# The delta rule's triangular inverse: five of its levels in packed 32x32 blocks, with transposes on VectorE

## The chip, the cores and the metric

One core of a Trainium2 chip runs the whole program. The metric is the device time of one execution in microseconds (us). Beside the plain runs one execution was profiled; views of its trace give starts from the start of its span.

## The reference

The program is a network of several blocks over 256 context and 256 latent tokens; only the chunked delta rule of the first block matters here. Per direction (forward, backward), head (4) and chunk of 64 tokens it needs the inverse of a unit lower triangular 64x64 matrix:

```python
def gdn_chunked(q, k, v, g, beta, s0):
    ...                                   # chunks of cs = 64 tokens
    decay = jnp.exp(jnp.where(tri_incl, diff, -jnp.inf))
    kb = kc * bc[..., None]
    vb = vc * bc[..., None]
    a_mat = jnp.where(tri_strict, jnp.einsum('nbhid,nbhjd->nbhij', kb, kc) * decay, 0.0)
    eye = jnp.eye(cs, dtype=jnp.float32)
    t_mat = lax.linalg.triangular_solve(eye + a_mat, jnp.broadcast_to(eye, a_mat.shape),
                                        left_side=True, lower=True, unit_diagonal=True)
    u = jnp.einsum('nbhij,nbhjd->nbhid', t_mat, vb)
    w = jnp.einsum('nbhij,nbhjd->nbhid', t_mat, kb * jnp.exp(gcum)[..., None])
    ...                                   # attn, then a scan over the chunks with u and w
```

## The kernel before

The engines' programs are written out by hand and synchronised by semaphores; every engine takes its instructions in the order in which they are written. The delta rule is computed twice, for the context (`st` = 0, "the first stream") and then for the latent tokens (`st` = 1, "the second stream"). Each stream has 256 tokens: two tiles of 128 tokens, each in two directions, so four **quarters** q. The kernel joins two chunks of 64 to 128 tokens, and inverts the 128x128 triangular matrix of each quarter for four heads at once. Partitions are tokens; a head has its own columns.

The inverse goes by doubling. `LEVELS` lists 28 **steps** k, seven levels of four quarters: step k works on level k // 4 and quarter k % 4. A level joins inverted blocks of size s to blocks of size 2s (s = 1, 2, 4, 8, 16, 32 and, in the seventh, 64):

- GpSimd (POOL) multiplies the matrix of the quarter, `a_halves` (AT, the two diagonal 64x64 halves), by a mask that leaves the blocks of this level: `lev_ct` (CT), L1646.
- TensorE (PE), `first_product(k)`: CT times the transposed inverse TT, into PSUM (L1011). In the first level the inverse is still the identity and both products with the identity are only transposes (L1002, L1003); in the seventh the cross block `a_cross` (AX) takes CT's place (L1015).
- ScalarE (ACT) copies this product to `lev_m` (M1), L1989.
- PE, `second_product(k)`: the inverse times M1 and, in a second matmul, the transpose of that (L1028, L1029), so that the inverse (TH) and its transpose (TT, both in `inv_t_u`) are both to hand. Step k's second product stands after step k+1's first.
- VectorE (DVE) subtracts both results from `inv_t_u` in one instruction of 512 columns (L2639).

All matmuls are float32 on 64x64 tiles of the 128x128 array: a first product has 8 (for each head two tiles), a second product 16 (for each head all four tiles), the seventh level 4 and 4 on one tile. In the end ACT copies the halves into `inv_u` (TU, L1997), DVE writes the seventh level's block there (L2645), and PE multiplies TU with values and keys (L1058, L1060; "the u and w products"), which the scan over the chunks needs.

Other work is woven into the steps by number k: `TURNS` puts eight 128x128 transposes of keys and values (L916, L918) behind steps 3 and 8 in the first stream and 16 and 20 in the second, which ACT (L1941, four copies of 128 columns a time) and DVE (L2565, two instructions of 512 columns a time) scale in the two steps that follow. In the first stream `spatial_gate` adds four transposes (L931) at each of the steps 12 to 15, their copies on ACT (L1949), and later squares and a square root on ACT (L1955, L1958); DVE's mean (L2573) at step 17 stands between them. In the second stream `spatial_products` adds four 128x128 matmuls (L945) at steps 4 to 7, and `first_outputs` the sums and the spread of a norm (L952, L959). Ahead of the inverse of a stream DVE computes AT and AX in `triangles` (L2503 to L2510), and GpSimd multiplies the queries by their decay, `decayed` (L1631).

Of the kernel before, what the change touches and what calls it, by code (L numbers as in the profile page):

```python
# [51 lines left out]
GDN_TABLES = [("cum", 2 * P), ("neg", 2 * P), ("eye", 64), ("lev", 12 * 64)]  # L52
# [66 lines left out]
def tables():  # L119
# [6 lines left out]
    jh, ih = j % 64, np.arange(64)[None, :]  # L126
    for d in range(2):
        for s in (1, 2, 4, 8, 16, 32):
            pair = (jh // (2 * s)) == (ih // (2 * s))
            lo, hi = (jh // s) % 2, (ih // s) % 2  # L130
            lev.append(pair & ((lo == 0) & (hi == 1) if d == 0 else (lo == 1) & (hi == 0)))
    gdn = np.concatenate([c.astype(f) for c in cum] + [np.where(c, 0, NEG).astype(f) for c in cum] + [(jh == ih).astype(f)]
                         + [m.astype(f) for m in lev], axis=1)
# [166 lines left out]
def two_blocks_kernel(nc, x_in, mem_in, a_head, a_stream, cond_rows, w_stream, cols, gdn_tables, late_tables, ident, ws_t, bs_row, ln_rows, w_uk, w_uv, out):  # L300
# [4 lines left out]
    with ctx:  # L305
# [40 lines left out]
        A32 = place("act", [P, T2])  # L346
# [10 lines left out]
        CT = place("lev_ct", [P, 2, HEADS, 64])  # L357
        M1 = place("lev_m1", [P, 2, HEADS, 64])
# [3 lines left out]
        DT = place("decay", [P, 2, HEADS, P])  # L362
        ER = place("exp_cum", [P, 2, HEADS, P])
# [40 lines left out]
        TTH = place("inv_t_u", [P, 2, 4, HEADS, 64])  # L404
        TT, TH = TTH[:, 0, :, :, :], TTH[:, 1, :, :, :]
# [124 lines left out]
        def sem(name):  # L530
# [24 lines left out]
                 "gv_t gv_vb gv_k u_zero lv_ct lv_m lv_m1 lv_x lv_tu lv_tc uw_ready u_out w_out on_sq on_ss on_root on_std on_bc on_n on_y on_hi y_b "  # L555
# [117 lines left out]
        def pair_of(i):  # L673

            return BKS[:, i:i + 2, 0:4 * 64].rearrange("p s (h j) -> p s h j", h=HEADS)

        def first_pair(st, k):

            if st == 0 or k % 2:
                return pair_of(2 if st else 2 + 2 * (k % 2))  # L680
            return PLS[:, :, 0:4 * 64].rearrange("p s (h j) -> p s h j", h=HEADS)
# [6 lines left out]
        NSTEP = len(LEVELS)  # L688
        block = ctx.enter_context(nc.Block())

        @block.tensor
        def _(pe):
# [277 lines left out]
            for st in range(2):  # L970
# [11 lines left out]
                pe.wait_ge(G["gb_at"], 7 if st else 4)  # L982
                pe.wait_ge(G["gb_e"], 14 if st else 8)


                def first_product(k):
                    lev, q = LEVELS[k]
                    b, at = k % 2, NSTEP * st
                    if lev < NLEV - 1:
                        pe.wait_ge(G["lv_ct"], (NSTEP - 4) * st + k + 1)  # L990
                    if k == 1:
                        pe.wait_ge(G["gb_ax"], 6 if st else 4)
                    if st and k == 4:
                        pe.wait_ge(G["gb_at"], 8)
                        pe.wait_ge(G["gb_e"], 16)
                    if lev == 0:
                        if k >= 2:
                            pe.wait_ge(G["lv_tu"], at + k - 1)
                        pair = first_pair(st, k)
                        for h in range(HEADS):  # L1000
                            for x, y in (HALVES, HALVES[::-1]):
                                mm(pair[x, 0, h, :], CT[x, b, h, :], ID[x, x], start=True, stop=True)  # L1002
                                last = mm(pair[y, 1, h, :], ID[x, x], CT[x, b, h, :], start=True, stop=True)  # L1003
                    else:

                        out_ = BK[k % 2][:, 0:4 * 64].rearrange("p (h j) -> p h j", h=HEADS)
                        pe.wait_ge(G["lv_tu"], at + (k - 1 if k < 6 else k - 3))
                        for h in range(HEADS):
                            if lev < NLEV - 1:
                                for x, y in (HALVES, HALVES[::-1]):  # L1010
                                    last = mm(out_[y, h, :], CT[x, b, h, :], TT[x, q, h, :], start=True, stop=True)  # L1011
                            else:
                                pe.wait_ge(G["gb_ax"], 4 * st + q + 1)
                                x = first_half(q)
                                last = mm(out_[x, h, :], AX[x, q // 2, h, :], TT[x, q, h, :], start=True, stop=True)  # L1015
                    last.then_inc(G["lv_m"], 1)

                def second_product(k):
                    lev, q = LEVELS[k]
                    b, at = k % 2, NSTEP * st  # L1020
                    pe.wait_ge(G["lv_m1"], (NSTEP - 4) * st + k - 3)
                    if k >= 6:
                        pe.wait_ge(G["lv_tu"], at + k - 1)
                    pair = pair_of(2 + 2 * b)
                    if lev < NLEV - 1:
                        for h in range(HEADS):
                            for x, y in (HALVES, HALVES[::-1]):
                                mm(pair[x, 0, h, :], TH[y, q, h, :], M1[y, b, h, :], start=True, stop=True)  # L1028
                                last = mm(pair[y, 1, h, :], M1[y, b, h, :], TH[y, q, h, :], start=True, stop=True)  # L1029
                    else:  # L1030
                        x = first_half(q)
# [1998 lines left out]
```

## Time and profile before

| | us |
|---|---|
| median of 3 runs (1611.73 to 1615.68) | 1612.52 |
| the profiled execution's own time | 1612.91 |
| its span, first to last instruction | 1610.9 |

The profiled execution is 0.4 us above the median of the runs; 2.0 us of it lie outside the span. The mean granted clock of TensorE over the span is 0.978 of full speed.

### The profile page before, as it was taken

The page shows a single profiled execution, that of the slowest core. Times are in us where ns is not written, and L with a number is a line of the kernel's source. Part 1 is how long each engine was busy: PE and PEld are TensorE (multiplying, and loading weights), DVE is VectorE, ACT ScalarE, POOL GpSimd, SP SyncE. Part 2 cuts the span into 40 slices and gives each one's busy share as a digit, 9 for nine tenths or more (in the row PEclk, how much of TensorE's full clock was granted, in tenths as well). Part 3 has the DMA queues.
Part 4 walks back from the last instruction along what each step waited for, and adds up shares of the span by engine and source line. Part 5 has one row for each costly group of instructions (what it writes and reads, how often), then busy time and mean ns, then how long its engine had stood idle before and what let it go on. Part 6 is the DMA issues. An engine that isn't in the chain of part 4 may idle for free.

```text
span 1610.9 us, 31037 instructions
## 1 busy us (share of the span) xinstructions
PE 1530.0 (95%) x11614; PEld 1360.3 (84%) x11614; DVE 1130.3 (70%) x1875; ACT 793.4 (49%) x1433; POOL 113.4 (7%) x134
## 2 busy tenths in 40 slices
PE   7999988899899999999899999999999889999998
PEld 6788877797688888878786799999998669999997
DVE  7986866544899888888645478875675756577653
ACT  4545562423545445322555567765435445666542
POOL 0000242412000000010000000001000001000000
PEclk9999998999899999999899999999999999999999
DMA  9355410003344454565431046566544214255552
GB/s 373 109 187 180 171 43 1 4 1 105 118 170 158 166 171 168 190 222 201 165 107 53 22 148 188 185 192 211 178 158 131 92 53 158 92 185 189 185 184 91
DMA packets 62878, 229.75 MB, mean 143 GB/s; under 512 B 6849, under 2 KB 8129, under 8 KB 62401
## 3 DMA queue, kind: packets, MB, share of 16 engines
q1 hardware_dynamic: 61616, 222.65, 41.0%
q0 software_dynamic: 1168, 5.80, 1.0%
q8 instruction: 65, 1.06, 0.3%
q14 instruction: 29, 0.23, 0.0%
HBM read 227.38 MB, written 1.05 MB: 142 GB/s over the span
## 4 chain that ended last, share of the span: by engine, by line
PE 83%; DVE 9%; ACT 4%; issue 3%; DMA 0%; DVEq 0%; POOL 0%; ACTq 0%; SPq 0%; POOLq 0%
PE proj L696 23%; PE proj L698 22%; PE proj L697 22%; DVE w_low L2304 1%; ACT w_high L1754 1%; PE bank L750 1%; PE bank L1011 1%; PE bank L1058 1%; PE bank L1028 1%; PE bank L758 1%; DVE mod_products L2408 1%; PE bank L1247 1%; PE proj L1232 1%; PE bank L1060 0%; PE proj L1233 0%
## 5 line engine op out<-in xcount | busy, mean ns | idle before, releaser
L696 PE MATMUL proj<-h_high,w_high 128*128 128x256 f32 (+1 forms) x1760 | 575.0, 327 | 14.8 <-DVE h_low L2338 6.4
L698 PE MATMUL proj<-h_high,w_low 128*128 128x256 f32 (+1 forms) x1760 | 564.5, 321 | 0.0
L697 PE MATMUL proj<-h_low,w_high 128*128 128x256 f32 (+1 forms) x1760 | 562.6, 320 | 0.0
L2304 DVE TENSOR_TENSOR w_low<-w_raw,w_high 128x1024 fp32r<-128x1024 f32 x320 | 390.3, 1224 | 140.7 <-ACT w_high L1754 139.5
L1754 ACT ACTIVATE w_high<-w_raw 128x1024 fp32r<-128x1024 f32 x320 | 335.2, 1053 | 234.2 <-PE proj L698 230.8
L696 PEld LDWEIGHTS proj<-h_high,w_high 128*128 128x128 f32 x1760 | 333.8, 190 | 47.2 <-issue 13.4
L698 PEld LDWEIGHTS proj<-h_high,w_low 128*128 128x128 f32 x1760 | 334.0, 190 | 26.5
L697 PEld LDWEIGHTS proj<-h_low,w_high 128*128 128x128 f32 x1760 | 333.5, 189 | 25.0
L696 PE MATMUL proj<-act_high,w_high 128*128 128x256 f32 (+1 forms) x608 | 190.6, 313 | 0.4 <-DVE w_low L2304 0.3
L698 PE MATMUL proj<-act_high,w_low 128*128 128x256 f32 (+1 forms) x608 | 189.8, 312 | 0.0
L697 PE MATMUL proj<-act_low,w_high 128*128 128x256 f32 (+1 forms) x608 | 189.2, 311 | 0.0
L696 PEld LDWEIGHTS proj<-act_high,w_high 128*128 128x128 f32 x608 | 114.1, 188 | 9.9 <-DVE w_low L2304 3.1
L698 PEld LDWEIGHTS proj<-act_high,w_low 128*128 128x128 f32 x608 | 114.3, 188 | 7.2
L697 PEld LDWEIGHTS proj<-act_low,w_high 128*128 128x128 f32 x608 | 113.8, 187 | 7.3
L2476 DVE SCALAR_TENSOR_TENSOR a_ring<-a_ring,cond_rows 128x1024 f32<-128x1024 f32 x80 | 103.0, 1287 | 0.0
L2476 DVE SCALAR_TENSOR_TENSOR mod_products<-a_ring,cond_rows 128x1024 f32<-128x1024 f32 x80 | 97.4, 1218 | 7.0 <-DMA a_ring<-a_stream 7.0
L1841 ACT ACTIVATE conv_in<-proj 128x512 f32<-128x512 f32 (+1 forms) x98 | 48.7, 497 | 108.3 <-PE proj L698 105.3
L1617 POOL TENSOR_TENSOR tmp<-tmp 128x256 f32<-128x256 f32 (+1 forms) x35 | 34.0, 978 | 733.7 <-ACT tmp L1770 555.2
L2381 DVE SCALAR_TENSOR_TENSOR conv_mid<-conv_in,cols_sb,conv_mid 128x512 f32<-128x512 f32 (+1 forms) x100 | 63.1, 631 | 28.0 <-ACT conv_mid L1842 27.9
L2383 DVE SCALAR_TENSOR_TENSOR conv_mid<-conv_in,cols_sb,conv_mid 128x512 f32<-128x512 f32 (+1 forms) x100 | 63.4, 634 | 12.6 <-DVE conv_mid L2381 5.0
L1842 ACT ACTIVATE conv_mid<-proj,cols_sb 128x512 f32<-128x512 f32 (+1 forms) x98 | 57.4, 586 | 0.0
L2397 DVE SCALAR_TENSOR_TENSOR x<-proj,mod,x 128x256 f32 (+1 forms) x48 | 21.7, 479 | 44.2 <-PE proj L698 44.2
(434 smaller groups left out, 1954.2 us busy)
## 6 DMA issues: line engine op xcount, KB each, us to landing
w_raw<-w_stream SPq DMA_DIRECT2D x322, 512.0 KB, 3.4
a_ring<-a_stream SPq DMA_DIRECT2D x80, 512.0 KB, 4.0
a_rows<-a_stream SPq DMA_DIRECT2D x8, 512.0 KB, 12.3
a_cols<-a_head SPq DMA_DIRECT2D x4, 1024.0 KB, 13.6
x<-x_in SPq DMA_DIRECT2D x1, 2048.0 KB, 8.7
late_tab<-late_tables POOLq DMA_DIRECT2D x1, 1408.0 KB, 6.7
cond_rows<-cond_rows POOLq DMA_DIRECT2D x1, 1024.0 KB, 5.0
x<-mem_in POOLq DMA_DIRECT2D x1, 1024.0 KB, 5.9
```

The costliest lines, as they stand in the source:

```text
L696: mm(out_, wh, xh, start=first, stop=False)
L697: mm(out_, wh, xl, start=False, stop=False)
L698: return mm(out_, wl, xh, start=False, stop=last)
L1617: nc.gpsimd.tensor_tensor(squares(name, 0), squares(name, 0), squares(name, k), ALU.add).then_inc(n_early, 1)
L1754: f(wh(n), RAW[:, n % 4, :], ACT.Copy).then_inc(w_high, 1)
L1841: f(XP[:, k % 2, 0:n, 1:SEQ + 1], first_bank(t)[:, 0:width].rearrange("p (s t) -> p s t", s=n), ACT.Copy)
L1842: f(C1[:, k % 2, 0:width], first_bank(t)[:, 0:width], ACT.Identity, scale=C[:, ds(taps + 3 * k + 1 + 3 * per * it, 1)]).then_inc(tile_out, 1)
L2304: v.tensor_tensor(wl(n), RAW[:, n % 4, :], wh(n), ALU.subtract).then_inc(w_low, 1)
L2381: v.scalar_tensor_tensor(o, XP[:, k % 2, 0:n, 0:SEQ], C[:, ds(taps + 3 * k + 3 * per * it, 1)], o, ALU.mult, ALU.add).then_inc(conv_mid, 1)
L2383: v.scalar_tensor_tensor(o, XP[:, k % 2, 0:n, 2:SEQ + 2], C[:, ds(taps + 3 * k + 2 + 3 * per * it, 1)], o, ALU.mult, ALU.add).then_inc(con ...
L2397: last = v.scalar_tensor_tensor(o, y, g, o, ALU.mult, ALU.add)
L2476: v.scalar_tensor_tensor(o, w, 1.0, cond[:, s, :], ALU.mult, ALU.mult, accum_out=MODF[:, ds(2 * (A_FIRST + j) + s + 2 * off, 1)]).then_inc ...
```

## The change

The inverse of the first six levels is no longer kept as 64x64 halves in two forms. Its four 32x32 diagonal blocks stand one above the other in 128 partitions and 32 columns a head (128 columns for four heads): T32 the transposed inverse, U32 the inverse. What else:

- **Ahead of the levels** GpSimd packs the diagonal 32x32 blocks of AT, per quarter: a multiplication by `own` (128x256), an addition of the two halves (128x128) into `conv_in`, and the first level's mask (128x128). All four quarters are packed before GpSimd goes on.
- **First level**: no product on PE. DVE subtracts the masked blocks from the identity (`first_blocks`) and transposes the result by its own 32x32 block transpose.
- **Second to fifth level**: first and second product have 16 matmuls each, on the four diagonal 32x32 tiles, 32 columns; the copy M1, the mask and DVE's subtraction have 128 columns. DVE then transposes the new T32 into U32 (`turned`), one step later.
- **Sixth level** (steps 20 to 23): joins 32x32 blocks to 64x64 halves, with 8 and 16 matmuls on 32x32 tiles. ACT copies T32's blocks to T64, GpSimd spreads U32's blocks over TU by a multiplication of 128x512, and DVE writes three blocks of 32x128 a step.
- **Seventh level**: as before, on 64x64 tiles, from T64 and TU.
- GpSimd fills T64 with zeros (128x1024) in both streams, ahead of the second level's masks; before, it filled TU in two halves in the first stream, in the middle of the levels.
- CT and M1 have four buffers instead of two, and the second products four banks. The tables have 1056 columns instead of 1344.

```diff
+            def masked(st, k):
+                lev, q = LEVELS[k]
+                if k >= 8:
+                    pool.wait_ge(G["lv_m"], PRODUCTS * st + k - 7)
+                elif k >= 4:
+                    pool.wait_ge(G["lv_i"], 8 * st + 2 * q + 2)
+                mask = gtab("lev", 5 * (q % 2) + lev, 32).unsqueeze(1).to_broadcast([P, HEADS, 32])
+                nc.gpsimd.tensor_tensor(CT[:, k % 4, :, :], a32(q), mask, ALU.mult).then_inc(G["lv_ct"], 1)
+
             for q in range(4):
                 decayed(0, q)
             for st in range(2):
                 if st:
                     decayed(1, 0)
+                for q in range(4):
+                    pool.wait_ge(G["gb_at"], 4 * st + q + 1)
...
+                    nc.gpsimd.tensor_tensor(AM2[:, q % 2, :, :], AT[:, q, :, :], own, ALU.mult).then_inc(G["lv_a"], 1)
+                    pool.wait_ge(G["lv_a"], 8 * st + 2 * q + 1)
+                    nc.gpsimd.tensor_tensor(a32(q), AM2[:, q % 2, :, 0:32], AM2[:, q % 2, :, 32:64], ALU.add).then_inc(G["lv_a"], 1)
+                    pool.wait_ge(G["lv_a"], 8 * st + 2 * q + 2)
+                    masked(st, q)
+                    if st and q == 0:
+                        decayed(1, 1)
                 for k, (lev, q) in enumerate(LEVELS):
...
+                    if 4 <= k < MASKS:
+                        masked(st, k)
+                    if k == 2:
...
+                        nc.gpsimd.memset(T64[:], 0.0).then_inc(G["u_zero"], 1)
+                    if lev == 5:
+                        pool.wait_ge(G["lv_u"], UPDATES * st + k - 7)
...
+                        last = nc.gpsimd.tensor_tensor(TU[:, q, :, :].rearrange("p h (g j) -> p h g j", g=4), blocks, diag, ALU.mult)
+                        last.then_inc(G["lv_d"], 1)
+                    if st and k in (4, 6):
+                        decayed(1, k // 2)
...
@@ tensor @@
                 def first_product(k):
                     lev, q = LEVELS[k]
...
+                    if k >= 6:
+                        pe.wait_ge(G["lv_m1"], PRODUCTS * st + k - 5)
+                    if lev < 6:
+                        done32(k - 4)
+                    out_ = first_bank_of(k)
+                    if lev < 5:
+                        pe.wait_ge(G["lv_ct"], MASKS * st + k + 1)
                         for h in range(HEADS):
+                            for x in BLOCKS:
+                                last = mm(out_[x, h, :], CT[x, k % 4, h, :], T32[x, q, h, :], start=True, stop=True)
...
                 def second_product(k):
                     lev, q = LEVELS[k]
+                    pe.wait_ge(G["lv_m1"], PRODUCTS * st + k - 3)
+                    if 1 < lev < 6:
+                        pe.wait_ge(G["lv_u"], UPDATES * st + k - 7)
+                    new = second_bank_of(k)
+                    if lev < 5:
                         for h in range(HEADS):
+                            for x in BLOCKS:
+                                last = mm(new[x, h, :], U32[x, q, h, :], M1[x, k % 4, h, :], start=True, stop=True)
...
@@ scalar @@
+                    if 20 <= k < 24:
...
+                        for g in (2 * (q % 2), 2 * (q % 2) + 1):
+                            last = f(T64[BLOCKS[g], q, :, within(g)], T32[BLOCKS[g], q, :, :], ACT.Copy)
...
@@ vector @@
+            def first_blocks(st, q):
+
+                eye = gtab("eye", 0, 32).unsqueeze(1).to_broadcast([P, HEADS, 32])
+                dve.wait_ge(G["lv_ct"], MASKS * st + q + 1)
+                v.tensor_tensor(U32[:, q, :, :], eye, CT[:, q, :, :], ALU.subtract).then_inc(G["lv_i"], 1)
+                dve.wait_ge(G["lv_i"], 8 * st + 2 * q + 1)
+                v.transpose(T32[:, q, :, :].rearrange("p h j -> p (h j)"), U32[:, q, :, :].rearrange("p h j -> p (h j)")).then_inc(G["lv_i"], 1)
+
+            def turned(st, k):
+
+                q = k % 4
+                dve.wait_ge(G["lv_t"], UPDATES * st + k - 3)
+                v.transpose(U32[:, q, :, :].rearrange("p h j -> p (h j)"), T32[:, q, :, :].rearrange("p h j -> p (h j)")).then_inc(G["lv_u"], 1)
...
                     decays(1, 2)
                     decays(1, 3)
+                    first_blocks(1, 0)
                     triangles(1, 2)
+                    first_blocks(1, 1)
                     triangles(1, 3)
                 for k, (lev, q) in enumerate(LEVELS):
...
+                    if k in ((2,) if st else (0, 1, 2)):
+                        first_blocks(st, k)
+                    if k >= 4:
+                        dve.wait_ge(G["lv_x"], PRODUCTS * st + k - 3)
+                    new = second_bank_of(k)
+                    if 1 <= lev < 5:
+                        v.tensor_tensor(T32[:, q, :, :], T32[:, q, :, :], new, ALU.subtract).then_inc(G["lv_t"], 1)
+                    if k == 4:
+                        first_blocks(st, 3)
+                    if 5 <= k <= 20:
+                        turned(st, k - 1)
```

The order of the engines' instructions moves at three places. GpSimd, from the last `decayed` of the first stream (the `qkv` row) to its second level; first before:

```order
L1631 TENSOR_TENSOR qkv<-qkv,exp_cum 128x4x128 [waits gb_k,gb_q,gb_e]
L1646 TENSOR_TENSOR lev_ct<-a_halves,gdn_tab 128x256 [waits lv_m,gb_at] x4
L1646 TENSOR_TENSOR lev_ct<-a_halves,gdn_tab 128x256 [waits lv_m] x5
L1651 MEMSET inv_u 128x1024 [waits m_acc]
L1653 DMA ln_rows_sb<-ln_rows 128x1024 [waits gb_q]
```

The same place in the changed kernel (three of the twelve packing rows stand once for each quarter; `inv_t_107` is T64):

```order
L1660 TENSOR_TENSOR qkv<-qkv,exp_cum 128x4x128 [waits gb_k,gb_q,gb_e]
L1681 TENSOR_TENSOR a_masked<-a_halves,gdn_tab 128x256 [waits gb_at]
L1683 TENSOR_TENSOR conv_in<-a_masked 128x128 [waits lv_a]
L1669 TENSOR_TENSOR lev_ct<-conv_in,gdn_tab 128x128 [waits lv_a]
...
L1697 MEMSET inv_t_107 128x1024 [waits m_acc]
L1669 TENSOR_TENSOR lev_ct<-conv_in,gdn_tab 128x128 [waits lv_i] x4
L1669 TENSOR_TENSOR lev_ct<-conv_in,gdn_tab 128x128 [waits lv_m]
```

Twelve packing instructions and the fill with zeros now stand between `decayed` and the first mask that a product on PE waits for.

TensorE, first stream, from the transposes of step 3 on, before (ahead of these rows stand the 64 matmuls of the first level, L1002 and L1003):

```order
L916 MATMUL proj<-ident_sb,qkv 128x128 [waits gb_e]
L916 MATMUL proj<-ident_sb,qkv 128x128 x3
L918 MATMUL proj<-ident_sb,qkv 128x128 x4
L1011 MATMUL bank<-inv_t_u,lev_ct 64x64 [waits lv_tu,lv_ct]
L1011 MATMUL bank<-inv_t_u,lev_ct 64x64 x7
```

And in the changed kernel, where these transposes come straight behind the projection's last tile (`inv_t_105` is T32, `inv_u_106` U32):

```order
L940 MATMUL proj<-ident_sb,qkv 128x128 [waits gb_e,tile_out]
L940 MATMUL proj<-ident_sb,qkv 128x128 x3
L942 MATMUL proj<-ident_sb,qkv 128x128 x4
L1028 MATMUL bank<-inv_t_105,lev_ct 32x32 [waits lv_ct,lv_i,gb_e]
L1028 MATMUL bank<-inv_t_105,lev_ct 32x32 x15
L1052 MATMUL bank<-lev_m_75,inv_u_106 32x32 [waits lv_m1]
L1052 MATMUL bank<-lev_m_75,inv_u_106 32x32 x15
```

The first level has left PE, and a product is 16 matmuls of 32x32.

VectorE, second stream, from the decays of the last quarter to the end of its triangles, before:

```order
L2495 SCALAR_TENSOR_TENSOR decay<-bank,log_cols,gdn_tab 128x128 x3
L2503 TENSOR_TENSOR attn_t<-bank,decay 128x512 [waits gb_k,gb_e]
L2504 TENSOR_TENSOR decay<-decay,proj 128x512
L2507 TENSOR_TENSOR a_halves<-bank,decay 64x256 [waits dve_step]
L2507 TENSOR_TENSOR a_halves<-bank,decay 64x256
L2510 TENSOR_TENSOR a_cross<-bank,decay 64x256
```

And after:

```order
L2554 SCALAR_TENSOR_TENSOR decay<-bank,log_cols,gdn_tab 128x128 x3
L2612 TENSOR_TENSOR inv_u_106<-gdn_tab,lev_ct 128x128 [waits lv_ct]
L2614 STREAM_TRANSPOSE inv_t_105<-inv_u_106 128x128 [waits lv_i]
L2562 TENSOR_TENSOR attn_t<-bank,decay 128x512 [waits gb_k,gb_e]
L2563 TENSOR_TENSOR decay<-decay,proj 128x512
L2566 TENSOR_TENSOR a_halves<-bank,decay 64x256 [waits dve_step]
L2566 TENSOR_TENSOR a_halves<-bank,decay 64x256
L2569 TENSOR_TENSOR a_cross<-bank,decay 64x256
L2612 TENSOR_TENSOR inv_u_106<-gdn_tab,lev_ct 128x128 [waits lv_ct]
L2614 STREAM_TRANSPOSE inv_t_105<-inv_u_106 128x128 [waits lv_i]
```

Two pairs of `first_blocks` now stand ahead of the triangles of the third and of the fourth quarter.

## Rows read from the trace of the kernel before

**Rows 1.** The page's first part: busy us (share of the span) xinstructions; its chain.

```profile
PE 1530.0 (95%) x11614; PEld 1360.3 (84%) x11614; DVE 1130.3 (70%) x1875; ACT 793.4 (49%) x1433; POOL 113.4 (7%) x134
PE 83%; DVE 9%; ACT 4%; issue 3%; DMA 0%; DVEq 0%; POOL 0%; ACTq 0%; SPq 0%; POOLq 0%
```

**Rows 2.** Timeline, GpSimd: start, duration, instruction [idle before it, what ended that].

```profile
193.48 1.30 POOL L1631 TENSOR_TENSOR qkv<-qkv,exp_cum 128x512 f32<-128x512 f32 x1 [6.78 <-ACT exp_cum L1911]
194.74 1.41 POOL L1646 TENSOR_TENSOR lev_ct<-a_halves,gdn_tab 128x256 f32<-128x256 f32 x2
202.96 0.95 POOL L1651 MEMSET inv_u<- 128x1024 f32 x1
276.32 0.72 POOL L1646 TENSOR_TENSOR lev_ct<-a_halves,gdn_tab 128x256 f32<-128x256 f32 x1 [0.96 <-DVE a_halves L2507]
```

**Rows 3.** Timeline, TensorE, first stream (xN: records, two a matmul, one a transpose).

```profile
199.34 0.60 PE L918 MATMUL proj<-ident_sb,qkv 128*128 128x128 f32 x4
199.87 1.15 PE L1011 MATMUL bank<-inv_t_u,lev_ct 64*64 64x64 f32 x32
...
214.43 0.62 PE L1011 MATMUL bank<-inv_t_u,lev_ct 64*64 64x64 f32 x14
...
216.09 0.62 PE L1011 MATMUL bank<-inv_t_u,lev_ct 64*64 64x64 f32 x14
```

**Rows 4.** Timeline, ScalarE, first stream.

```profile
215.16 0.38 ACT L1989 ACTIVATE lev_m<-bank 128x256 f32<-128x256 f32 x1 [2.52 <-PE bank L1011]
215.44 0.59 ACT L1949 ACTIVATE uv<-proj 128x512 f32<-128x512 f32 x1
230.50 0.84 ACT L1997 ACTIVATE inv_u<-inv_t_u 64x256 f32<-64x256 f32 x2
```

**Rows 5.** Timeline, VectorE, both streams.

```profile
201.80 0.69 DVE L2639 TENSOR_TENSOR inv_t_u<-inv_t_u,bank 128x512 f32<-128x512 f32 x1 [1.76 <-PE bank L1029]
209.09 0.69 DVE L2639 TENSOR_TENSOR inv_t_u<-inv_t_u,bank 128x512 f32<-128x512 f32 x1 [0.30 <-PE bank L1029]
211.84 0.69 DVE L2639 TENSOR_TENSOR inv_t_u<-inv_t_u,bank 128x512 f32<-128x512 f32 x1 [0.86 <-PE bank L1029]
212.44 1.28 DVE L2565 TENSOR_TENSOR k_decay<-proj,factors 128x512 f32<-128x512 f32 x2
224.18 0.65 DVE L2573 TENSOR_SCALAR small<-small 128x4 f32<-128x4 f32 x1
237.46 0.43 DVE L2645 TENSOR_SCALAR inv_u<-bank 64x256 f32<-64x256 f32 x1
275.38 0.86 DVE L2507 TENSOR_TENSOR a_halves<-bank,decay 64x256 f32<-64x256 f32 x2
323.71 0.43 DVE L2645 TENSOR_SCALAR inv_u<-bank 64x256 f32<-64x256 f32 x1 [0.68 <-PE bank L1033]
```

**Rows 6.** Chain that ended last, second stream: start, us, what.

```profile
279.47 1.12 PE bank L1011 x16
280.60 1.59 PE proj L945 x8
...
283.26 1.09 PE proj L945 x8
...
285.43 1.09 PE proj L945 x8
...
290.70 0.47 PE bank L1011 x16
...
298.14 2.05 PE proj L959 x16
```

**Rows 7.** Stages of 4 us: busy PE, PEld, DVE, ACT, POOL; PE's clock, DMA share, GB/s.

```profile
222.00:226.00 4.00, 2.12 (x95) 1.90 (x87) 2.13 (x4) 1.52 (x5) 2.18 (x3) 1.00 0.01 4
234.00:238.00 4.00, 2.79 (x37) 2.21 (x35) 2.15 (x6) 3.39 (x7) 0.52 (x1) 0.90 0.00 0
318.00:322.00 4.00, 3.88 (x65) 3.74 (x58) 2.10 (x5) 3.20 (x8) 0.00 (x0) 0.64 0.02 4
```

More of the change, by code:

```diff
@@ L345, in two_blocks_kernel @@
         SG = place("silu_g", [P, T2])
-        A32 = place("act", [P, T2])
+        AG = place("act", [P, T2])
         cursor[0] = after_tmp
@@ L362, in two_blocks_kernel @@
         DT = place("decay", [P, 2, HEADS, P])
+        cursor[0] = masked_at
+        AM2 = place("a_masked", [P, 2, HEADS, 64])
+        cursor[0] = decay_at + 2 * HEADS * P * 4
         ER = place("exp_cum", [P, 2, HEADS, P])
@@ L403, in two_blocks_kernel @@
         cursor[0] = inverse_at
-        TTH = place("inv_t_u", [P, 2, 4, HEADS, 64])
-        TT, TH = TTH[:, 0, :, :, :], TTH[:, 1, :, :, :]
+        T32 = place("inv_t32", [P, 4, HEADS, 32])
+        U32 = place("inv_u32", [P, 4, HEADS, 32])
+        T64 = place("inv_t64", [P, 4, HEADS, 64])
         TU = place("inv_u", [P, 4, HEADS, P])
@@ L671, in last_half, with within, a32, m64 @@
             return HALVES[1 - q % 2]
[L673 to L681, printed above, removed]
+        BLOCKS = [slice(32 * g, 32 * g + 32) for g in range(4)]
+        def within(g):
+            return slice(32 * (g % 2), 32 * (g % 2) + 32)
+        def a32(q):
+            return XP[:, q // 2, 0, 1 + q % 2 * P:1 + (q % 2 + 1) * P].rearrange("p (h j) -> p h j", h=HEADS)
+        def m64(b):
+            return XP[:, b, 1, 1:SEQ + 1].rearrange("p (h j) -> p h j", h=HEADS)
+        def merged(a, d):
+            return (2 * a, 2 * a + 1) if d == 0 else (2 * a + 1, 2 * a)
+        def first_bank_of(k, w=32):
+            return BK[k % 2][:, 0:HEADS * w].rearrange("p (h j) -> p h j", h=HEADS)
+        def second_bank_of(k, w=32):
+            return BK[2 + k % 4][:, 0:HEADS * w].rearrange("p (h j) -> p h j", h=HEADS)
         TURNS = [(3, 8), (16, 20)]
@@ L981, in _, with done32 @@
                     rows(1, 3)
[L982 to L983 removed]
+                def done32(k):
+                    if k < 4:
+                        pe.wait_ge(G["lv_i"], 8 * st + 2 * k + 2)
+                    else:
+                        pe.wait_ge(G["lv_t"], UPDATES * st + k - 3)
                 def first_product(k):
                     lev, q = LEVELS[k]
[L988 to L999, printed above, removed]
[L1000 to L1007 removed]
@@ new lines, in first_product @@
+                    if k == 4:
+                        pe.wait_ge(G["gb_e"], 8 * st + 8)
+                    if k >= 6:
[5 more added lines that the diff above has]
+                        pe.wait_ge(G["lv_ct"], MASKS * st + k + 1)
+                        for h in range(HEADS):
+                            for x in BLOCKS:
+                                last = mm(out_[x, h, :], CT[x, k % 4, h, :], T32[x, q, h, :], start=True, stop=True)
+                    elif lev == 5:
+                        for h in range(HEADS):
+                            for a in range(2):
+                                r, s = merged(a, q % 2)
+                                last = mm(out_[BLOCKS[s], h, :], AT[BLOCKS[r], q, h, within(s)], T32[BLOCKS[r], q, h, :], start=True, stop=True)
+                    else:
+                        pe.wait_ge(G["gb_ax"], 4 * st + q + 1)
+                        pe.wait_ge(G["lv_tc"], 4 * st + q + 1)
+                        pe.wait_ge(G["lv_s"], 4 * st + q + 1)
+                        x, y = first_half(q), last_half(q)
@@ L1008, in first_product @@
                         for h in range(HEADS):
[L1009 to L1015, printed above, removed]
+                            last = mm(first_bank_of(k, 64)[y, h, :], AX[x, q // 2, h, :], T64[x, q, h, :], start=True, stop=True)
@@ new lines, in _ @@
+                    if 5 <= k <= 20:
+                        turned(st, k - 1)
+                    if lev == 5:
+                        dve.wait_ge(G["u_zero"], st + 1)
+                        dve.wait_ge(G["lv_d"], 4 * st + q + 1)
+                        for a in range(2):
+                            r, s = merged(a, q % 2)
+                            last = v.tensor_scalar(TU[BLOCKS[r], q, :, BLOCKS[s]], new[BLOCKS[r], :, :], -1.0, None, ALU.mult)
+                            if a == q % 2:
+                                last = v.tensor_scalar(T64[BLOCKS[s], q, :, within(r)], new[BLOCKS[s], :, :], -1.0, None, ALU.mult)
+                        last.then_inc(G["lv_s"], 1)
```

123 lines of the change are left out of this document (56 added, 67 removed).

## The prediction

> **What bounds the kernel now.** I read the page's first part and the chain first. TensorE is busy for 95% of the span and makes 83% of the chain, VectorE 9%, ScalarE 4%, GpSimd 0% [rows 1]; the rest of the program is dense matmuls that the change doesn't touch. So the question is only when the u and w products of each stream can start. The stages show the DMA engines at 0.00 to 0.02 during the levels [rows 7]: no transfer can take up what the levels gain or lose, and I pass it to the end one to one. Next I read the engines' timelines through the two inverses. The first runs from GpSimd's first mask at 194.74 [rows 2] to VectorE's last block, 237.46 + 0.43 = 237.89; the second ends at 323.71 + 0.43 = 324.14 [rows 5]. In both, the same work is bound by different engines in turn, so I cut each into four stretches. The sum is made against the profiled execution, 1612.91, which is 0.4 above the median of the runs shown. About 0.3% (4.8 us) is what a measurement of this kernel can tell from no change.
>
> **Prices.** GpSimd: 128x256 takes 1.41 / 2 = 0.705, 128x512 1.30 [rows 2]; 512 columns less 256 leave 0.60, so 128 columns should take about 0.705 - 0.30 = 0.41 (no less than 0.35, half of 256 columns; no more than 0.705). From the end of VectorE's a_halves, 275.38 + 0.86 = 276.24, to the mask at 276.32 [rows 2, 5] is 0.08; a hand-over within GpSimd I take at 0.1 (0.03 to 0.2). VectorE: 512 columns take 0.69 alone, and 0.60 from start to start (211.84 to 212.44); 64x256 takes 0.43 [rows 5]. So 128 columns cost about 0.29. No transpose by VectorE is in the trace: nearest is that subtraction, so 0.29 too, between 0.17 and 0.69. A step's subtraction and transpose take 0.58 where the one instruction took 0.61: VectorE gains nothing. ScalarE: 128x256 takes 0.38 and 128x512 0.59 [rows 4], so 128 columns 0.27; T64's two copies 0.55 instead of 0.84.
>
> TensorE: a 64x64 product of 8 matmuls streams for 0.47 at full clock [rows 6], each matmul sharing the array with one neighbour. A 32x32 product has 16 matmuls of half the columns, four side by side: 0.21 to 0.23, if time goes by columns; the upper bound is 0.47, as now. At half clock these are 0.43 to 0.47. The first M1 copy starts 0.73 after its product (214.43 to 215.16) [rows 3, 4], so 0.26 lies behind the stream; I leave that.
>
> **The clock** decides which of the two prices counts. At 222 to 226 TensorE is busy for only 2.12 of 4 us and the granted clock stays 1.00 (2.4 GHz): there the products use two and four 64x64 tiles. It falls in the seventh level: 0.90 at 234 to 238 with 2.79 us busy, 0.64 at 318 to 322 with 3.88 us busy [rows 7]. That level uses one 64x64 tile, a quarter of the array. What the engine did before it fell was thus work on a quarter of the array, both times. It comes back after dense work: the first four 128x128 products of `spatial_products` take 1.59, the second four 1.09 [rows 6]. The new levels run on four 32x32 tiles, a quarter of the array again, and TensorE waits ahead of them for GpSimd (below). I therefore take half clock (1.2 GHz) for most of the new levels, full clock around the 128x128 transposes and products. The Trainium skill (TensorE: Matmul & The Clock Gate, Part 1) says that the throttled state is the default and activity releases it; the falling rows agree with this, and by it TensorE's levels would start slow after the wait for GpSimd.
>
> **First stream** (full clock / half clock, us against before):
> - Start. GpSimd's last `decayed` ends at 193.48 + 1.30, its next instruction starts at 194.74 [rows 2]. Then it packs four quarters, each 0.705 + 0.41 + 0.41 and two hand-overs, 1.73: 6.9; then 0.95 for the zeros [rows 2] (in their old place no product waited for them), 0.41 for the mask, about 0.15 to reach TensorE. The first product starts at 203.15, where the second level started at 199.87 [rows 3]: **+3.3 / +3.3**. The first level's products had stood here; with them gone TensorE merely waits.
> - To the end of the keys' scaling, 212.44 + 1.28 = 213.72 [rows 5]. VectorE binds. The first update came 1.93 after the first product (199.87 to 201.80) [rows 3, 5]; now 1.35 (-0.6). Two waits of 0.30 and 0.86 for TensorE [rows 5] go (-1.15); shorter steps give -0.5, the fourth quarter's `first_blocks` takes 0.58: **-1.7**. At half clock the first update is 0.5 later, and the second turn of eight transposes, two groups of 0.5 to 0.6 [rows 3], lasts 1.1 longer while VectorE waits: **-0.1**.
> - To the mean at 224.18. Four steps of 1.66 (214.43 to 216.09) [rows 3] hold four transposes (0.6) and two products (0.94): with 0.46 for the products 1.15, four times -0.5, and -0.6 from the shorter steps behind: **-2.6**. ScalarE fits in (0.27 + 0.59 + 0.2). At half clock two such steps take 1.2 + 0.86 = 2.06 until the transposes have lifted the clock (+0.4 each, then -0.5 each), and -0.6: **-0.8**.
> - To 237.89. Squares, a root and copies on ScalarE bind; M1 and T64 copies save some 0.11 and 0.29 a step, 1.2 in four steps of the sixth level, of which VectorE's three writes and GpSimd's spread of 128x512 (1.30, as `decayed`) take back half: **-0.6**. At half clock the seventh level's products and the sixth's are longer: four of 0.47: +2.0, **+1.4**.
>
> **Between** the streams nothing moves: the u and w products start at half clock before (0.64 in their approach) as after.
>
> **Second stream**:
> - Start. Behind a_halves, 276.24, GpSimd has 0.08 + 1.73 + 0.95 + 0.41 + 0.15 to do; the two early `first_blocks` pairs push a_halves back by 1.2. First product 280.75, before 279.47 [rows 6]: **+1.3 / +1.3**.
> - Four steps of 2.17 (283.26 to 285.43), of which 1.09 are products of 128x128 [rows 6]; now 1.7, but a `decayed` of 1.27 stands between the first masks and takes back part of -1.9, and these dense products keep the clock up: **-1.3 / -1.3**.
> - To the end of the spread at 298.14 + 2.05 = 300.19 [rows 6] ScalarE's squares and root and the sums bind: **-0.2**; if the clock has fallen by then, the spread takes 4.1: **+2.0**.
> - To 324.14: 14 steps with two products, each 0.47 [rows 6], lose 0.48: 6.7, of which VectorE (0.58 a step and 1.21 for every scaling) leaves half: **-3.4**. At half clock the products last 0.94 again: **-0.3**.
>
> Sums: full clock -1.6 - 3.6 = -5.2, 1607.7; half clock +3.8 + 1.7 = +5.5, 1618.4. Less 0.4 for the median: 1607.3 and 1618.0.
>
> **The rivals.**
> - *The clock holds* (ends on the other side): 1607.3. For it: TensorE kept 1.00 at 2.12 us busy in four [rows 7]. Against it: the quarter array of the seventh level. It decides where half of the 10.7 us between the sums is reached, so with full clock in half of the levels the time is that of before.
> - *A 32-column matmul costs as much as a 64-column one*: the products keep 0.47 at full clock. The gains of -0.6 at the first update, -2.0 in the transposing steps and about 2.2 of the second stream go: -5.2 + 4.8 = -0.4, 1612. Nothing in the rows has fewer than 64 columns on a small tile. The Trainium skill (TensorEngine Tiling (Array Packing), Instruction Overhead) has a fixed cost of some 60 cycles a matmul, which speaks for this rival; no run here shows it yet.
> - *GpSimd and the transposes are dearer*: 128x128 at 0.705 and hand-overs of 0.2 make a packed quarter 2.5 and the mask 0.705, +3.5 in the first stream and +1.1 in the second, 1622.6 on top of half clock; with the transposes at 0.69 VectorE binds everywhere and about 2 more come, 1625.
> - *The change removes nothing*, as masks and copies bind: with each stretch but the two starts at 0 it is +4.6, 1617; not told from the forecast by time alone, only by the clock.
>
> **How the numbers follow.** Half clock 0.45, clock holds 0.25, dear columns 0.12, dear GpSimd 0.18. Half clock, 1618, is the likeliest, itself between 1614 and 1622. Faster than 1607.7 is half of the second case and a bit: 0.18. Within 0.3% (1607.7 to 1617.3): the other half, dear columns, and a part of the first: 0.36. Slower: 0.46. The range reaches from the second case, 1606, to the dear GpSimd, 1625.
>
> **What would show it.** TensorE's first 32x32 product at about 203.2 and 280.8, with GpSimd busy from 194.7 until then. Granted clock near 0.5 in the stages from 203 to 214 and from 302 to 320 (the rival: 1.00). A first product from its start to its end 0.43 at half clock, 0.23 at full. The first u and w products at about 241.7 and 330 (clock held: 236 and 319). VectorE's transposes at 0.29. The prediction is wrong if GpSimd's 128x128 instructions aren't near 0.41, if four 32x32 tiles keep the clock, or if waits between small instructions that no row shows set the steps.

## The result, and the profile after

The changed kernel takes 1626.82 us (median of 4 runs, 1625.83 to 1628.24) where the kernel before takes 1612.12 in the same runs: the ratio is 1.0087, with an interval of 1.0070 to 1.0105, so 14.7 us slower. The forecast was 1618, the range 1606 to 1625: the sign was right, the size was not. The profiled execution has a span of 1624.0 (before 1610.9, so 13.1 more).

In the changed kernel L1028 is the first product and L1052 the second on 32x32 tiles (second to fifth level), L1033, L1057 and L1058 are those of the sixth level, L1087 is the first of the u and w products, and `inv_t` and `inv_u` stand for T32 and U32 (T64 and TU where they are wider). Where the time went, stretch by stretch of the prediction (starts from both traces; what a stretch added is worked out as the difference of two shifts):

| up to | before | after | added here | forecast |
|---|---|---|---|---|
| first product, first stream | 199.87 | 203.31 | +3.4 | +3.3 |
| end of the keys' scaling | 213.72 | 219.14 | +2.0 | -0.1 |
| the mean | 224.18 | 230.20 | +0.6 | -0.8 |
| first u product | 237.94 | 247.62 | +3.7 | +1.4 |
| first product, second stream | 279.47 | 290.55 | +1.4 | +1.3 |
| end of the spread | 300.19 | 315.12 | +3.9 | +0.7 |
| first u product | 324.19 | 338.62 | -0.5 | -0.3 |

The sum is 14.4 up to there; the spans differ by 13.1, so 1.3 us of it come back later in the program, which was not followed up.

The start is as forecast. GpSimd, first stream (start, duration, instruction), which answers to [rows 2]:

```profile
194.86 0.73 POOL L1681 TENSOR_TENSOR a_masked<-a_halves,gdn_tab 128x256 f32<-128x256 f32 x1
195.66 0.46 POOL L1683 TENSOR_TENSOR conv_in<-a_masked 128x128 f32<-128x128 f32 x1
196.20 0.45 POOL L1669 TENSOR_TENSOR lev_ct<-conv_in,gdn_tab 128x128 f32<-128x128 f32 x1
196.61 0.72 POOL L1681 TENSOR_TENSOR a_masked<-a_halves,gdn_tab 128x256 f32<-128x256 f32 x1
...
201.81 0.95 POOL L1697 MEMSET inv_t<- 128x1024 f32 x1
```

A quarter is packed in 196.61 - 194.86 = 1.75 us (forecast 1.73), 128x128 takes 0.45, and a hand-over 0.07 to 0.08. In the first stream the clock is also as forecast. Stages of 4 us (busy PE, PEld, DVE, ACT, POOL; PE's clock, DMA share, GB/s), against [rows 7]:

```profile
202.00:206.00 4.00, 2.58 (x160) 2.38 (x160) 0.90 (x4) 1.99 (x9) 2.00 (x5) 0.50 0.02 4
218.00:222.00 4.00, 2.96 (x90) 2.46 (x83) 2.03 (x6) 1.02 (x4) 0.83 (x2) 0.50 0.00 0
230.00:234.00 4.00, 1.74 (x118) 1.74 (x120) 0.84 (x5) 1.87 (x7) 1.30 (x2) 0.50 0.00 0
298.00:302.00 4.00, 2.71 (x167) 2.37 (x167) 2.54 (x8) 1.39 (x3) 3.77 (x6) 1.00 0.01 4
306.00:310.00 4.00, 3.62 (x167) 3.47 (x166) 1.02 (x4) 2.00 (x5) 1.17 (x3) 0.50 0.02 4
```

Half clock holds from 202 to 222 and again from 230, and the stage at 298 shows full clock behind the dense products of the second stream. There half clock was forecast from 302 to 320; it read 0.50 from 306 to 314, but 0.89 and 1.00 in the two stages from 314 to 322. But look at the busy times: from 230 to 234 every engine is busy for less than half of the stage. At half clock a bound engine should be full. So something else is waited for. TensorE's timeline, first stream, against [rows 3]:

```profile
212.95 0.25 PE L1028 MATMUL bank<-inv_t,lev_ct 32*32 32x32 f32 x1 [1.03 <-issue]
213.07 0.65 PE L1052 MATMUL bank<-lev_m,inv_u 32*32 32x32 f32 x32
213.50 0.66 PE L1028 MATMUL bank<-inv_t,lev_ct 32*32 32x32 f32 x32
...
216.63 0.26 PE L1028 MATMUL bank<-inv_t,lev_ct 32*32 32x32 f32 x2 [1.64 <-issue]
...
228.38 0.23 PE L1028 MATMUL bank<-inv_t,lev_ct 32*32 32x32 f32 x4 [1.55 <-issue]
...
232.26 0.28 PE L1028 MATMUL bank<-inv_t,lev_ct 32*32 32x32 f32 x4 [2.39 <-issue]
```

A product follows the last at 0.43 (213.07 to 213.50), as forecast for half clock; at full clock it is 0.27 (295.35 to 295.62), a little above the 0.21 to 0.23 taken. Yet TensorE stops for 1.0 to 2.4 us, in the middle of a product (the row at 212.95 is a product's last record), and what ends the stop is "issue": nothing that the profile shows. What TensorE waited for in the levels of the first stream (line, what for: us in total, times, longest), of the changed kernel:

```profile
PE bank L1028 <- issue: 7.3, 5, 2.4
PE bank L1028 <- POOL lev_ct L1669: 6.6, 2, 6.2
PE bank L1057 <- issue: 1.8, 1, 1.8
...
PE bank L1052 <- issue: 0.7, 1, 0.7
```

and of the kernel before:

```profile
PE bank L1028 <- ACT lev_m L1989: 2.5, 2, 1.4
PE bank L1011 <- issue: 1.5, 1, 1.5
...
PE bank L1028 <- issue: 0.8, 1, 0.8
```

The stops sum to 9.8 us after and 2.3 before. The second stream has one of 2.72 at 303.67 and two more of 1.7 in all, where before had one of 0.9. So 7.5 and 3.5 us of the 14.7 are stops. Where one stop follows the other, 125 to 127 records lie between them. Before each the trace's list of transfers has one of 16,384 bytes on an instruction queue (start, size, duration):

```
210.64 16384 B 0.95     TensorE goes on at 212.95
214.19 16384 B 0.91     TensorE goes on at 216.63
225.99 16384 B 0.98     TensorE goes on at 228.38
229.61 16384 B 1.27     TensorE goes on at 232.26
234.03 16384 B 0.96     TensorE goes on at 236.18
```

From the end of a transfer to the end of the stop it is 1.2 to 1.5 us, and the next transfer starts 1.2 to 1.8 us after a stop ended: one stop follows the other by 3.7 to 3.9 us (212.95 to 216.63, 228.38 to 232.26 to 236.18). The stops of the kernel before end in the same way: a transfer at 207.99 took 1.51, and TensorE went on at 210.84, 1.3 us after its end.

### The profile page after: what moved, and what is told of

It reads as the page before. It is cut to its first block, busy times and chain, and to the rows that moved or that the text cites. A ratio compares the mean times of both kernels' runs of the same rounds, so it can differ in the third digit from the quotient of the medians.

```text
span 1624.0 us, 31631 instructions
## 1 busy us (share of the span) xinstructions
PE 1525.3 (94%) x11870; PEld 1356.2 (84%) x11870; DVE 1127.0 (69%) x1931; ACT 787.7 (49%) x1433; POOL 117.2 (7%) x150
## 4 chain that ended last, share of the span: by engine, by line
PE 72%; DVE 5%; ACT 3%; issue 2%; DVEq 0%; ACTq 0%; POOL 0%
PE proj L720 20%; PE proj L721 20%; PE proj L722 20%; DVE w_low L2363 1%; ACT w_high L1809 1%; PE bank L774 1%; PE bank L782 1%; PE bank L1276 1%; PE proj L1261 1%; PE proj L1263 0%; PE proj L1262 0%; DVE scores L2933 0%; DVE pair_small L2934 0%; PE bank L1357 0%; PE bank L1350 0%
## 5 line engine op out<-in xcount | busy, mean ns | idle before, releaser
L720 PE MATMUL proj<-h_high,w_high 128*128 128x256 f32 (+1 forms) x1760 | 575.0, 327 | 14.4 <-DVE h_low L2397 6.4
```

The costliest lines, as they stand in the source:

```text
L720: mm(out_, wh, xh, start=first, stop=False)
```

## Experiments

Two theories stood against each other: **I**, TensorE waits for its own instructions, of which the change makes more in less time; **C**, the half clock is what costs.

**e1: the same columns, a quarter of the instructions.**

```diff
-                        for h in range(HEADS):
-                            for x in BLOCKS:
-                                last = mm(out_[x, h, :], CT[x, k % 4, h, :], T32[x, q, h, :], start=True, stop=True)
+                        for x in BLOCKS:
+                            last = mm(out_[x, :, :], CT[x, k % 4, 0, :], T32[x, q, :, :], start=True, stop=True)
```

(and so in the second product)

> The changed kernel, but in the second to fifth level a product has 4 matmuls of 128 columns (one per 32x32 tile, with the first head's weights for all four heads) instead of 16 of 32 columns: the same columns on the same tiles, a quarter of TensorE's instructions; three heads of four get wrong products there. Theory I (instruction supply): in the changed kernel TensorE stops for 0.7 to 2.7 us about every 128 matmul records, with no wait that the profile shows, until 1.3 us after the end of a 16 KB transfer on the instruction queue; these stops sum to some 9.7 us in the first stream and 4 us in the second. Here 768 of some 1380 records per stream go, so the stops go: 1613 to 1617 us, with the clock still at half. Theory C (half clock is the cause): the same columns at the same clock take the same time: 1625 to 1628.

Measured: 1613.66 us (before 1611.93 in these runs; ratio 1.0014, 1.0005 to 1.0022). By the ratios (1.0087 - 1.0014) x 1612 = 11.8 us come back, as theory I said; by C none would. What TensorE waited for in the first stream names no "issue" any more:

```profile
PE bank L1027 <- POOL lev_ct L1667: 6.6, 2, 6.2
PE bank L1055 <- ACT lev_m L2044: 3.5, 3, 2.4
PE bank L1050 <- ACT lev_m L2044: 2.3, 3, 1.3
```

And the clock was still at half in much of it, as two stages show:

```profile
202.00:206.00 4.00, 2.53 (x40) 1.25 (x40) 0.86 (x4) 1.94 (x9) 2.02 (x4) 0.50 0.00 0
218.00:222.00 4.00, 4.00 (x41) 2.49 (x41) 0.92 (x4) 1.60 (x7) 0.82 (x2) 0.51 0.01 4
```

From the first product (203.35) to the first u product (240.25) it takes 36.9 us, in the changed kernel 44.3, before 38.1. A product itself has not become cheaper: it still takes 0.43 at half clock (218.82 to 219.25), with 8 records instead of 32. So a fixed cost of a matmul isn't what came back.

**e2: full clock, the same products.**

```diff
+                    if k == 4:
+                        pe.wait_ge(G["gb_e"], 8 * st + 8)
+                        pe.wait_ge(G["gb_ax"], 4 * st + 4)
+                        for i in range(3 if st else 6):
+                            mm(BK[1][:], ID[:], GTAB[:, 0:512], start=True, stop=True)
...
+                        mm(BK[k % 2][:, 256:512], ID[:], GTAB[:, 0:256], start=True, stop=True)
```

> The changed kernel with dense matmuls of no use: six of 128x512 (three in the second stream) while TensorE waits for GpSimd ahead of the levels, and one of 128x256 ahead of each first product of the second to fifth level, all on columns of a bank that nobody reads. Theory C: the granted clock stays at 1.00, and most of the 10.7 us between the sums at full and at half clock come back, less some of the 0.45 us of each added matmul: 1614 to 1620. Theory I: the clock goes up, the instructions don't come sooner, the stops get longer by what the products get shorter: 1624 to 1632.

Measured: 1630.38 us (ratio 1.0119, 1.0099 to 1.0139). The stages behind the start of the levels have full clock:

```profile
206.00:210.00 4.00, 3.48 (x197) 2.54 (x196) 3.24 (x9) 2.26 (x10) 2.34 (x5) 1.00 0.10 20
210.00:214.00 4.00, 3.01 (x88) 2.19 (x83) 2.26 (x6) 0.38 (x2) 2.51 (x5) 1.00 0.84 273
214.00:218.00 4.00, 2.63 (x126) 1.92 (x126) 2.19 (x6) 2.62 (x10) 0.90 (x2) 1.00 0.30 112
```

and the stops stay, 8.7 us in the first stream:

```profile
PE bank L1029 <- issue: 3.5, 4, 1.5
PE bank L1053 <- issue: 2.9, 2, 1.8
PE bank L1034 <- issue: 2.3, 1, 2.3
```

(the lines have moved by one). From 218 to 230 the clock fell once more (0.50 at its lowest); in the second stream it read 1.00 from 298 to 326. At full clock two stops are 4.1 us apart (214.05 to 218.18, 126 records), no less than the 3.7 to 3.9 at half clock. Full clock over most of the levels gives nothing back here; what the added matmuls cost is in the time, though, and was not measured by itself.

**e4: the same columns, twice the instructions.**

```diff
-                                last = mm(out_[x, h, :], CT[x, k % 4, h, :], T32[x, q, h, :], start=True, stop=True)
+                                for c in (slice(0, 16), slice(16, 32)):
+                                    last = mm(out_[x, h, c], CT[x, k % 4, h, :], T32[x, q, h, c], start=True, stop=True)
```

> The changed kernel with each 32-column matmul of the second to fifth level cut into two of 16 columns: the same columns, twice the instructions in these levels (1024 more records per stream). Theory I: one more 16 KB transfer of some 3.65 us for each 128 records, so 8 x 3.65 = 29 us per stream, 1680 us in all. Theory C, with time going by columns: 1627. A fixed cost per matmul, which doubles 0.86 us of products in each of 16 steps a stream: about 1654.

Measured: 1682.43 us (ratio 1.0444, 1.0424 to 1.0465), 2 us from theory I; the dear matmul is 28 us off, C 55. The page counts TensorE's records and the transfers of the instruction queue (queue, kind: packets, MB, share). The changed kernel, e4 and e1, in this order:

```profile
PE 1525.3 (94%) x11870; PEld 1356.2 (84%) x11870; DVE 1127.0 (69%) x1931; ACT 787.7 (49%) x1433; POOL 117.2 (7%) x150
...
q8 instruction: 67, 1.10, 0.3%
```

```profile
PE 1564.9 (93%) x13918; PEld 1393.1 (83%) x13918; DVE 1127.8 (67%) x1931; ACT 788.8 (47%) x1433; POOL 116.6 (7%) x150
...
q8 instruction: 83, 1.36, 0.3%
```

```profile
PE 1515.3 (94%) x10334; PEld 1339.5 (83%) x10334; DVE 1126.7 (70%) x1931; ACT 786.9 (49%) x1433; POOL 116.8 (7%) x150
...
q8 instruction: 55, 0.90, 0.2%
```

2048 records more are 16 packets more, 1536 fewer are 12 fewer: one packet of 16 KB for 128 records in both cases, which makes 64 bytes for a weight load or a matmul. The 16 packets more cost (1.0444 - 1.0087) x 1612 = 57.5 us, 3.6 us each. In the first stream of e4 the stops keep this pace throughout: 15 blocks of 128 records pass from 208.83 to 263.21, 3.63 us each. In the second stream some 6 us have another cause: from 316.51 to 331.24 TensorE runs without a stop, at half clock where the changed kernel came to full clock and with products twice as long, and takes 14.7 us instead of 8.4. The Trainium skill (Runtime: NRT & Kernel Launch, Instruction fetch mechanics) has the same blocks of 16 KiB and 256 instructions and calls their cost mostly hidden; the size agrees, but here, where 128 records are done in less than 3.6 us, it isn't hidden, and the measurement decides.

**v1: fewer instructions with no work left out.** It keeps the kernel before and its 64x64 halves. As the inverses of the first five levels fill 32x32 diagonal blocks only, VectorE's block transpose of 128x256 gives TH out of TT, and the second matmul of every pair goes.

```diff
-                        for h in range(HEADS):
-                            for x, y in (HALVES, HALVES[::-1]):
-                                mm(pair[x, 0, h, :], TH[y, q, h, :], M1[y, b, h, :], start=True, stop=True)
-                                last = mm(pair[y, 1, h, :], M1[y, b, h, :], TH[y, q, h, :], start=True, stop=True)
+                        if lev < 5:
+                            new = BK[2 + k % 4][:, 0:4 * 64].rearrange("p (h j) -> p h j", h=HEADS)
+                            for h in range(HEADS):
+                                for x in HALVES:
+                                    last = mm(new[x, h, :], TH[x, q, h, :], M1[x, b, h, :], start=True, stop=True)
...
+                    if 5 <= k <= 20:
+                        p = (k - 1) % 4
+                        dve.wait_ge(G["lv_tu"], NSTEP * st + k)
+                        v.transpose(TH[:, p, :, :].rearrange("p h j -> p (h j)"), TT[:, p, :, :].rearrange("p h j -> p (h j)")).then_inc(G["lv_u"], 1)
```

> The kernel before with 64x64 halves, in which VectorE's 32x32 block transpose of 128x256 gives the second form of the inverse in the first five levels: the first level leaves TensorE, and a second product of the second to fifth level has 8 matmuls instead of 16, on the two diagonal 64x64 tiles (the sixth level's 16 stand on these two tiles as well); no packing by GpSimd. Theory I: some 860 matmul records per stream instead of 1240 to 1290, three transfers fewer, and no start delayed: 1600 to 1608. Theory C: products stream as long as before, the clock holds as long as two tiles of 64x64 hold it, and VectorE's step grows from 0.61 to some 0.85: 1610 to 1616.

Measured: 1611.78 us (ratio 0.9999, 0.9989 to 1.0008): theory I's 1600 to 1608 is missed, and the kernel is as fast as before, not faster. No stop is left, and 768 records are gone (10846 against 11614 [rows 1]). Two things take up the gain. The start is delayed after all: TensorE waits 2.6 us for GpSimd's mask, and its first product starts at 201.29 instead of 199.87. From there to the first u product it takes 37.1 us instead of 38.1. And products cost what they did, as TensorE's timeline shows among the transposes of `spatial_gate`:

```profile
217.07 0.66 PE L931 MATMUL proj<-ident_sb,uv 128*128 128x128 f32 x4
217.65 0.68 PE L1002 MATMUL bank<-inv_t_u,lev_ct 64*64 64x64 f32 x16
218.17 0.63 PE L1025 MATMUL bank<-lev_m,inv_t_u 64*64 64x64 f32 x16
218.73 0.66 PE L931 MATMUL proj<-ident_sb,uv 128*128 128x128 f32 x4
```

A step is again 1.66 (217.07 to 218.73): a second product of 8 matmuls on two tiles streams as long as one of 16 on four tiles did. Of the variants that compute the whole result it alone is not slower than the kernel before.

**e5: few instructions and full clock**, the edits of e1 and e2 in one kernel.

> The few instructions of e1 (a quarter of the matmuls in the second to fifth level, wrong weights for three heads) together with the dense matmuls of e2. With the supply out of the way this prices the clock. If half clock costs what the prediction's sums had (10.7 us between half and full), e1's 1613.7 falls to 1604 to 1608, some of the added matmuls paid for; if VectorE, ScalarE and GpSimd set the steps once the instructions come, 1611 to 1616.

Measured: 1616.77 us (ratio 1.0026, 1.0017 to 1.0035), 3 us above e1 by the medians, 2 by the ratios, and just over the second forecast. The stages read 1.00 up to the sixth level, and no time comes back. But the added matmuls lie on TensorE's path: one takes 0.60 from its start to the product's (204.69 to 205.29), and TensorE was busy for all of the time from 210 to 214 and from 218 to 226. From the first product to the first u product it takes 36.9 us, as in e1. So what the half clock costs without the stops stays open: in the first stream full clock gave back about what these matmuls took, over both streams less.

**e6: the kernel before with few instructions.**

```diff
+                        if lev < NLEV - 1:
+                            for x, y in (HALVES, HALVES[::-1]):
+                                last = mm(out_[y, :, :], CT[x, b, 0, :], TT[x, q, :, :], start=True, stop=True)
...
+                        for x, y in (HALVES, HALVES[::-1]):
+                            mm(pair[x, 0, :, :], TH[y, q, 0, :], M1[y, b, :, :], start=True, stop=True)
+                            last = mm(pair[y, 1, :, :], M1[y, b, 0, :], TH[y, q, :, :], start=True, stop=True)
```

> The kernel before, in the second to sixth level with 6 matmuls of 256 columns a step instead of 24 of 64 (one head's weights for all heads, wrong products): the same columns on the same tiles, 720 matmul records fewer of some 1240 per stream. Theory I: the kernel before too stops for its instructions in places (1.6 us at 210.8, 0.9 at 223.1, 1.0 at 309.1, with no wait that the profile shows); these go: 1607 to 1610. If it is not bound by them: 1611 to 1613.

Measured: 1608.76 us against 1612.71 (ratio 0.9970, 0.9960 to 0.9981): 4 us, as theory I said, and no wait for "issue" is left. The kernel before already lost about that much to its instructions.

**e7: the start made 0.95 us earlier.**

```diff
-                    if k == 2:
+                    if k == 7:
```

(the step at which GpSimd fills T64 with zeros)

> The changed kernel with the zeros of T64 (0.95 us on GpSimd) behind the masks of the second level instead of ahead of them. If the late start is paid in full, 0.95 us in each stream come back: 1624.5 to 1625.5. If the stops for instructions take it up (TensorE starts earlier and waits longer), nothing: 1626 to 1628.

Measured: 1626.53 us (ratio 1.0071, 1.0058 to 1.0085); by the ratios it is 2.6 us below the changed kernel, but the intervals overlap, so time alone doesn't decide. The traces, of one execution each, say more. From the transposes ahead of the levels to the first product and to the first u product, in the changed kernel and then in e7:

```profile
195.99 0.66 PE L940 MATMUL proj<-ident_sb,qkv 128*128 128x128 f32 x4 [0.69 <-ACT gate L1983]
...
203.31 0.92 PE L1028 MATMUL bank<-inv_t,lev_ct 32*32 32x32 f32 x53 [6.22 <-POOL lev_ct L1669]
...
247.62 1.65 PE L1087 MATMUL bank<-v_beta,inv_u 128*128 128x128 f32 x6 [0.84 <-DVE inv_u L2726]
```

```profile
196.78 0.66 PE L940 MATMUL proj<-ident_sb,qkv 128*128 128x128 f32 x4 [0.69 <-ACT gate L1983]
...
203.23 0.98 PE L1028 MATMUL bank<-inv_t,lev_ct 32*32 32x32 f32 x57 [5.35 <-POOL lev_ct L1669]
...
248.36 1.01 PE L1087 MATMUL bank<-v_beta,inv_u 128*128 128x128 f32 x3 [0.84 <-DVE inv_u L2726]
```

The first product comes after 6.45 instead of 7.32, 0.87 sooner; the first u product after 51.58 instead of 51.63. The stops sum to 10.4 instead of 9.8. In the second stream it is the same: from the last of these rows to the first product 42.16 us instead of 42.93, and from there to the first u product 49.06 instead of 48.07. In these executions, what GpSimd gives back the instructions take.

## Why the prediction was wrong

- **The step that failed** is that a product was priced by what it streams: "A 32x32 product has 16 matmuls of half the columns, four side by side: 0.21 to 0.23, if time goes by columns". The streaming came out about so, 0.43 at half clock and 0.27 at full. What both sums lacked is a term for the instructions that a product takes: a step before has 24 matmuls, a changed one 32, and the first level with its 64 matmuls, which had spread the work, is gone. Between the first product and the first u product of the first stream stand 1304 records, ten blocks of 128; at the 3.6 to 3.9 us of a block in a chain that is an estimated 37 to 40 us, all of the time that the sum at half clock had for them (203.15 to 241.7). From 208 to 236 TensorE stops seven times. The term is worth some 12 us (e1), which is more than the range allowed.
- **The transfers**: "no transfer can take up what the levels gain or lose" is the premise that fell. What the rows show as 0.01 and 4 GB/s at 222 to 226 [rows 7] is one transfer of 16,384 bytes on the instruction queue, at 224.34. So small a share of the DMA engines does not tell whether an engine waits for it. The last of the prediction's signs of being wrong, "waits between small instructions that no row shows", came true.
- **The waits** were to be seen. The kernel before stops for "issue" three times in the levels, 1.5, 0.8 and 0.9 us, with no releaser; the prediction passed over them. They sum to 3.2 us, and without them e6 is 4 us faster.
- **The clock**: right in the first stream up to 222, too low for the second half of the second stream's levels (0.89 and 1.00 from 314 to 322), and not the reason. With full clock and the same products the kernel is no faster (e2): the stops stay, and their distance with them.
- **The start**: right, 3.4 and 1.4 us for 3.3 and 1.3. But it is not simply added to the rest: in the profiled execution of e7 0.87 us of it came back in the first stream and were lost to the stops.
- **VectorE**: a subtraction and a transpose together are cheaper than taken. The changed kernel, VectorE:

```profile
207.00 0.27 DVE L2710 TENSOR_TENSOR inv_t<-inv_t,bank 128x128 f32<-128x128 f32 x1
207.19 0.29 DVE L2620 STREAM_TRANSPOSE inv_u<-inv_t 128x128 f32<-128x128 f32 x1
207.41 0.65 DVE L2638 TENSOR_TENSOR k_decay<-proj,factors 128x512 f32<-128x512 f32 x1
```

  Each lasts about 0.29, as taken, but they overlap: the pair takes 0.41 from its start to that of the next instruction, where 0.58 stood. VectorE had room to gain almost 0.2 a step, and the stops left it idle.
- **The spread** at half clock, 4.1 forecast, took 3.70 (311.42 to 315.12): near, and too high.
- **The rivals**: "the clock holds" fell with the rows. "A 32-column matmul costs as much as a 64-column one" was nearest to the cause, as it counted matmuls, but a fixed cost of a matmul isn't what binds. In e1, with a quarter of the matmuls, a product takes 0.43 at half clock as in the changed kernel: there time goes by columns. In e4 a product with 16 columns a matmul has 64 records in 0.85 us (223.53 to 224.38), in the changed kernel one with 32 columns 32 records in 0.43, both 13 ns a record at half clock: below 32 columns time goes by matmuls. With four tiles side by side that is 4 x 13.3 = 53 ns for a record on its tile, 64 cycles of 1.2 GHz. The Trainium skill (TensorEngine Tiling (Array Packing), Instruction Overhead) has some 60 cycles of overhead for a matmul, which agrees for one record at half clock; a float32 matmul here is two records, and at full clock 0.27 us for 32 records make 34 ns, 81 cycles of 2.4 GHz. By this rival e4 should have cost 28 us; it cost 57, in the first stream at the pace of the blocks.

With the stops gone (e1) the rest of the sum is 1.0014, +2.3 us, between the forecast's -5.2 and +5.5: without the missing term the sum at half clock was some 3 us too high.

## What to carry to other kernels

Count an unrolled stretch's instructions as well as its columns: 128 records of TensorE had to last some 3.6 us here, and cutting work into more and smaller matmuls lost where it did not. A wait that ends on "issue" in the middle of a group of matmuls, at even distances, was that shortage here; the distance was no shorter at full clock (e2), and the wait swallowed what was gained in front of it (e7). The cheapest test is to merge matmuls at the same number of columns.

## What was not expected

A transfer of 16 KB lasts 0.9 to 1.3 us, but a chain of stops runs at 3.6 to 3.9 us a transfer: the next one starts only 1.2 to 1.8 us after TensorE went on. Why it isn't asked for sooner stays open; after a wait of 6 us for GpSimd TensorE got through some 200 records before the first stop.
